# The order of the seven half-size products in two output projections

**Trace summary.** One profiled execution on the slowest core, in us unless ns is written; L12 is line 12 of the kernel. 1 busy time (PEld: TensorE's weight loads), 2 busy tenths in 40 slices (PEclk: granted clock), 3 DMA queues, 4 the chain that ended last, 5 costly groups with the idle time before them and its releaser, 6 DMA issues.

```text
span 1281.0 us, 14905 instructions
## 1 busy us (share of the span) xinstructions
PE 1229.1 (96%) x6163; PEld 605.3 (47%) x6163; DVE 324.4 (25%) x733; ACT 145.2 (11%) x325; POOL 8.0 (1%) x34
## 2 busy tenths in 40 slices
PE   9999999999999999999998999999998999999986
PEld 8868885758544333334333333433333344333322
DVE  2262234371742211212111111211111131211112
ACT  2223232102210000000000000000000000000001
POOL 1000000000000000000000000000000000000000
PEclk9999999999999999999999999999999999999999
DMA  9953233257489999999999999999999999999996
GB/s 333 315 207 118 80 132 131 99 180 288 172 340 414 426 429 427 427 428 428 428 429 429 428 429 429 427 429 430 427 429 429 428 427 429 426 427 429 427 428 259
DMA packets 60883, 454.69 MB, mean 355 GB/s; under 512 B 7276, under 2 KB 14120, under 8 KB 35112
## 3 DMA queue, kind: packets, MB, share of 16 engines
q1 hardware_dynamic: 58600, 452.49, 86.1%
q10 hardware_dynamic: 2240, 1.58, 0.4%
HBM read 453.00 MB, written 1.05 MB: 354 GB/s over the span
## 4 chain that ended last, share of the span: by engine, by line
PE 71%; DMA 27%; SPq 1%; DVE 1%; issue 0%; ACT 0%; DVEq 0%; ACTq 0%
PE ps L1386 33%; DMA r_odd<-in_w_gu_dram 15%; PE ps L916 13%; DMA ring<-in_w_down_dram 12%; PE ps L1236 4%; PE ps L923 3%; PE ps L1363 3%; PE ps L1379 3%; PE ps L1460 2%; PE ps L969 1%; PE ps L1491 1%; PE ps L1486 1%; PE ps L1136 1%; PE ps L1307 1%; PE ps L1289 1%
## 5 line engine op out<-in xcount | busy, mean ns | idle before, releaser
L1386 PE MATMUL ps<-r_odd,r_memT 128*64 128x512 f32 x1024 | 225.2, 594 | 13.9 <-DMA r_odd<-in_w_gu_dram 13.9
L1386 PE MATMUL ps<-ring,r_memT 128*64 128x512 f32 x1024 | 225.8, 594 | 13.1 <-DMA ring<-in_w_gu_dram 12.4
L1386 PE MATMUL ps<-ring,r_kx 128*64 128x512 f32 x768 | 176.9, 609 | 12.7 <-DMA ring<-in_w_down_dram 12.7
L2082 DVE TENSOR_SCALAR r_ga<-ps 128x512 f32<-128x512 f32 x32 | 22.1, 692 | 637.3 <-PE ps L1386 637.3
L1386 PEld LDWEIGHTS ps<-r_odd,r_memT 128*64 128x64 f32 x1024 | 73.0, 137 | 163.6 <-issue 135.8
L1386 PEld LDWEIGHTS ps<-ring,r_memT 128*64 128x64 f32 x1024 | 71.9, 137 | 161.3 <-issue 135.6
L916 PE MATMUL ps<-r_odd,ring 128*128 128x256 f32 x576 | 128.6, 381 | 0.0
L1386 PEld LDWEIGHTS ps<-ring,r_kx 128*64 128x64 f32 x768 | 55.0, 140 | 131.7 <-issue 108.5
L916 PEld LDWEIGHTS ps<-r_odd,ring 128*128 128x128 f32 x576 | 108.9, 191 | 17.2 <-issue 2.6
L857 ACT ACTIVATE r_ga<-r_ga 128x512 f32<-128x512 f32 x32 | 20.1, 630 | 461.1 <-DVE r_ga L2082 461.1
L1363 PE MATMUL ps<-r_dm,r_x 128*128 128x128 f32 x512 | 65.8, 282 | 0.0
(11 more groups left out here) (358 smaller groups left out, 837.6 us busy)
## 6 DMA issues: line engine op xcount, KB each, us to landing
ring<-in_w_gu_dram SPq DMA_DIRECT2D x61, 2048.0 KB, 27.0
r_odd<-in_w_gu_dram SPq DMA_DIRECT2D x60, 2048.0 KB, 28.2
ring<-in_w_down_dram SPq DMA_DIRECT2D x47, 2048.0 KB, 22.6
r_gbx<-in_w_down_dram SPq DMA_DIRECT2D x15, 2048.0 KB, 28.5
ring<-in_w_in_dram SPq DMA_DIRECT2D x7, 2048.0 KB, 14.0
r_odd<-in_w_gu_dram SPq DMA_DIRECT2D x8, 1024.0 KB, 14.5
ring<-in_w_gu_dram SPq DMA_DIRECT2D x6, 1024.0 KB, 6.8
ring<-in_w_k_x_dram SPq DMA_DIRECT2D x2, 2048.0 KB, 9.5
```

The lines of the kernel that those rows point to most:

```text
L1386: last = mm(ps[n * SLOTS:(n + 1) * SLOTS, bk, :], stationary_, moving(n), start=start, stop=stop, skip_group_check=True)
L2082: V.tensor_scalar(gact, ps[:, GBK, :], 7.0, None, ALU.min).then_inc(g_limited, 1)
```

**Starting point.**

- time, median of 3 runs: 1280.13 us (1278.42 to 1282.32)
- the profiled execution, its time: 1282.71 us
- its span in the trace: 1281.0 us
- TensorE busy: 1229.1 us, 96%
- VectorE busy: 324.4 us, 25%
- first projection in the trace: from 262.00 us, 56 matmul instructions
- second projection: from 331.67 us, 56 matmul instructions
- granted TensorE clock: 0.993
- DMA in slices 14 to 39 of 40 (from 416 us): 426 to 430 GB/s

**Computes.**

```python
merged = jax.nn.sigmoid(gate_a) * (y_a @ w_up_a) + jax.nn.sigmoid(gate_b) * (y_b @ w_up_b)
x = x + merged @ w_o_mix                 # first projection, "om"
...
o = jnp.einsum('bhtm,bmhd->bthd', p, v).reshape(B, T, D)
x = x + o @ w_o_x                        # second projection, "ro"
x = x + moe_ffn(rmsnorm(x, g_ffn), ...)  # 32 experts, the rest of the time
```

**Change tried.** The order of the products becomes 1, 2, 3, 7, 5, 6, 4: product 6, which reads `w1`, moves from the fourth place behind product 5. Product 7 then waits for the second sum only; product 5 still needs `b22 - b11`, which VectorE forms after product 3 has ended. VectorE's additions follow the same order, so that `b21 - b11` is formed ahead of the additions of product 6. The waits that named product 5 as the last of its kind (the transposes, the squares of ScalarE, one weight transfer) name product 6. The transfers into the place of `w2` (`om0`, `ox0`) still wait for product 5.

```diff
-SEVEN = (1, 2, 3, 6, 7, 5, 4)
+SEVEN = (1, 2, 3, 7, 5, 6, 4)
...
-            filled_of(sp, "roP5")
+            filled_of(sp, "roP6")
             odd_half(1, 1, 0)
...
-                        drained_of(act, f"{prefix}P{(5, 4)[t]}")
+                        drained_of(act, f"{prefix}P{(6, 4)[t]}")
...
-                pe.wait_ge(sums_ready, 5 * turn + 3)
-                product(6, lambda k: sums[:, 1, k], w1[:, 0:4])
+                pe.wait_ge(sums_ready, 5 * turn + 2)
                 product(7, lambda k: sums[:, 2, k], w2[:, 0:4])
                 pe.wait_ge(sums_ready, 5 * turn + 4)
                 product(5, lambda k: sums[:, 0, k], w2[:, 4:8])
+                product(6, lambda k: sums[:, 1, k], w1[:, 0:4])
                 pe.wait_ge(sums_ready, 5 * turn + 5)
                 product(4, lambda k: src[:, 4 + k, P:2 * P], w1[:, 4:8], range(2))
-                drained_of(pe, f"{prefix}P5")
+                drained_of(pe, f"{prefix}P6")
...
                 product_added(3)
-                product_added(6)
                 V.tensor_tensor(b21, b21, b11, ALU.subtract).then_inc(sums_ready, 1)
                 product_added(7)
                 product_added(5)
+                product_added(6)
```

**Outcome.** About level: a run takes 0.17% more time than it did.

| | before | after |
|---|---|---|
| time, median of 16 runs each | 1280.27 us (1278.42 to 1282.32) | 1282.33 us (1280.82 to 1286.21) |
| ratio after / before | | 1.0017, 95% interval 1.0010 to 1.0024 |
| the profiled execution, its time | 1282.71 us | 1282.81 us |
| its span in the trace | 1281.0 us | 1281.1 us |
| granted TensorE clock | 0.993 | 0.994 |

The kernel became slower by 0.17%, about 2.1 us: clear of its uncertainty, and less than 0.3%.

The account below looks back on a forecast made before the run. TensorE was taken to bound both projections, VectorE just ahead of it. Waits of 1.05 + 0.15 + 1.3 = 2.5 us on 1280.13 gave 1282.6 us, between 1279.3 and 1285.2.

Parts of the forecast that it names:

- Product 5 waits for its weight block: Both projections, product 5 now fifth: TensorE stands about 1.05 us in the first and 0.15 us in the second for line 1917's subtraction.
- The transposes wait for a third addition: Transposes in both projections wait for product 6's three additions instead of product 5's two: 0.64 us each, 1.3 us in both.
- The earlier transfers buy nothing: Transfer into the second weight buffer goes out 3.3 us sooner without gain; DMA engines stood still before it and wait at 370 us.
- The delay goes to the end whole: After the projections: DMA runs at full rate from about 400 us, so a late release is not made up.

**Why the prediction was right.**

The forecast was 1282.6 us, within 0.3% of before and on its slower side, from 2.5 us of new waiting by TensorE. The kernel took 1282.33 us against 1280.27 us: 0.17% more (interval 0.10 to 0.24%). That the median came within 0.3 us of the forecast is in part luck: the interval of the loss runs from 1.3 to 3.1 us.

**The main cause** is that TensorE now waits twice in each projection for VectorE, which does the same work as before in nearly the same order. With both waits taken away and the new order kept, the stretch from the first projection's first matmul to the first expert's first matmul went from 107.97 us back to 105.80 us (105.83 us in the kernel before), and the time to 1280.84 us, ratio 1.0002 (0.9993 to 1.0011).

**Product 5 waits for its weight block.** The step said: product 5 moves from sixth to fifth place, while VectorE reaches the subtraction `b22 - b11` no sooner; TensorE stands 1.05 us in the first projection and 0.15 us in the second. It held. In the traces product 4 starts 0.98 and 0.10 us later, counted from each projection's first matmul. The difference of the two projections was in the rows of before: VectorE starts the subtraction, of 2.29 us, 12.27 us after the first matmul in the first and 11.38 us in the second, and TensorE wants the result at 13.73 us. So it ends 0.83 us too late in the one and 0.06 us early in the other; the remaining 0.15 to 0.16 us, alike in both, lie between the end of the subtraction and product 5's regular pace. The step had put about 0.2 us there. With the subtraction in two halves, of which the first is enough to begin, the stretch fell by 1.03 us and these matmuls ran without a break.

**The transposes wait for a third addition.** The step said 0.64 us in each projection, 1.3 us in all. It was slightly too large: 0.55 us in each, 1.1 us in all. The weight load of the transposes starts 0.60 us later (idle for 1.16 us in place of 0.56 us), since three additions take 1.89 us where two took 1.29 us: 0.04 us of the miss is that the step took half of 1.29 us for the third. For the other 0.05 us the rows offer one reading: the matmuls themselves had not stood there before. Only the weight load waited: the four matmuls of product 4's first half began at 282.60 us, at 0.43 us each the next was due at 284.32 us, and there the first transpose stands. After, the matmuls wait too, for 0.33 us by their modelled ends, and product 4's second half starts 0.55 us later behind its first. The prediction took the idle time of the weight load for that of the whole engine. With the wait set on the two additions that the transposes need, the stretch fell by 1.07 us; the time of that kernel, 1282.3 us (1280.7 to 1283.0), is too coarse to show it by itself.

**The earlier transfers buy nothing.** The step said so because the DMA engines have a pause on either side of them. With the transfers put back behind the sixth product, where they stood before, the stretch was 108.00 us and the time 1282.83 us, ratio 1.0022 (1.0013 to 1.0031), beside 1.0017 (1.0010 to 1.0024) with them early. A loss of 2 us by them or a gain of 3 us is excluded; the time leaves room for a gain of up to 2 us, of which the stretch shows nothing. That the DMA engines then wait for the first expert is in the traces: in all seven kernels the first transfer behind the pause goes out 5.06 to 5.07 us after the first expert's first matmul, however early the transfers before it went.

**The delay goes to the end whole.** The step argued from a DMA rate that is full from about 400 us to the end, so that a late release is not made up. With 10.26 us of extra matmuls put into the projections of the kernel before, the time rose by 0.97% (0.80 to 1.13%), which is 10.2 to 14.5 us. In that kernel's trace and in that of the kernel before, the first transfer on the chain that ended last begins 162.65 us after the first expert's first matmul, so up to there nothing was made up. In the small, the 2.14 us of the stretch and the 2.06 us between the medians agree.

The sum was 2.5 us where the stretch shows 2.14 us; of the 0.36 us about 0.2 us are the third addition and 0.12 us product 5's waits. What stays open is what the earlier transfers are worth, below the 2 us that these runs resolve, and why the extra matmuls raised the median by 12.2 us and not by 10.3 us.

**What to carry to other kernels.**

Before two steps of one engine are exchanged, write down for each the time at which its input is ready on the other engine, counted from a common start: the exchange here cost the time by which the step that moved forward ran ahead of its input, 0.98 us in one place and 0.10 us in another with the same code. A wait on "this product is added everywhere" can ask for more than the next step needs; after a change of order the same line can wait for a longer job, and a semaphore raised where the data are ready shortened the path by 1.1 us over the two projections. And where one execution's span scatters by microseconds outside the place of the change, compare a stretch that begins and ends around that place: spans of 1281.0 and 1281.1 us hid a loss of 2.1 us.

**What the runs showed that was not expected.**

The scatter lies on both sides of the projections: in seven profiled executions with the same code up to there the first projection began between 259.24 and 262.00 us, and from the first expert to the end of the span it took 911.7 to 914.4 us, while from the first projection's first matmul to the first expert's the same waits repeated within 0.03 us (107.97 and 108.00 us; 105.83 and 105.80 us). And two subtractions of 1024 elements a partition, of 1.22 us each, overlapped by 0.08 us and took 2.36 us on VectorE where one of 2048 took 2.29 us, so that cutting a job in two, to hand over the first half 1.1 us sooner, cost 0.07 us.
